# Third gate's product inside the key selection, and selected values streamed past stationary probabilities

**Profile.** One profiled execution on the slowest core, in us unless ns is written; L12 is line 12 of the kernel. 1 busy time (PEld: TensorE's weight loads), 2 busy tenths in 40 slices (PEclk: granted clock), 3 DMA queues, 4 the chain that ended last, 5 costly groups with the idle time before them and its releaser, 6 DMA issues. The chain is left out here.

```text
span 6515.0 us, 58079 instructions
## 1 busy us (share of the span) xinstructions
PE 5121.9 (79%) x19738; PEld 3109.6 (48%) x19738; DVE 2479.3 (38%) x5046; ACT 1071.1 (16%) x2064; POOL 116.8 (2%) x133
## 2 busy tenths in 40 slices
PE   7766759971887689998987667599618876899989
PEld 3343423640555656663444434136415556566633
DVE  0187550759632111113102874507586321111131
ACT  0011200034222110000010112000342221100000
POOL 0000000010000000000000000000100000000000
PEclk9867779985996579999997677799859965799999
DMA  3167561110011211101021675610100112110010
GB/s 105 33 206 245 179 201 44 34 53 3 11 66 62 100 42 62 36 20 67 31 84 43 204 248 169 205 47 19 53 13 1 66 62 100 48 65 30 18 67 31
DMA packets 362506, 516.78 MB, mean 79 GB/s; under 512 B 151021, under 2 KB 172078, under 8 KB 358024
## 3 DMA queue, kind: packets, MB, share of 16 engines
q1 hardware_dynamic: 283864, 426.94, 20.0%
q0 software_dynamic: 4608, 83.89, 3.2%
q10 hardware_dynamic: 73728, 2.13, 0.6%
HBM read 492.84 MB, written 25.17 MB: 80 GB/s over the span
## 5 line engine op out<-in xcount | busy, mean ns | idle before, releaser
L1809 PE MATMUL PS<-xT,wg 128*128 128x344 f32 x2304 | 694.1, 454 | 13.0 <-DMA Y<-in_w_a_dram 13.0
L1809 PEld LDWEIGHTS PS<-xT,wg 128*128 128x128 f32 x2304 | 439.8, 191 | 243.2 <-DMA Y<-in_w_a_dram 13.2
L378 PE MATMUL PS<-pf_w,xT 128*128 128x512 f32 (+3 forms) x1152 | 424.4, 521 | 10.8 <-DMA pf_w<-in_w_in_dram 10.8
L378 PE MATMUL PS<-pi_w,xT 128*128 128x128 f32 (+7 forms) x1440 | 311.3, 370 | 13.0 <-DMA pi_w<-in_w_in_dram 13.0
L1651 DVE SCALAR_TENSOR_TENSOR cv<-uT,cwT,cv 128x1024 f32<-128x1024 f32 x240 | 307.7, 1282 | 6.1
L378 PEld LDWEIGHTS PS<-pf_w,xT 128*128 128x128 f32 (+1 forms) x1152 | 196.8, 196 | 219.9 <-issue 208.8
L955 PE MATMUL PS<-vga,Pda 128*8 128x512 f32 x768 | 142.8, 831 | 157.8 <-DMA vga<-in_cache_fox_kv_dram 154.1
L378 PE MATMUL PS<-pu_w,xT 128*128 128x512 f32 (+1 forms) x576 | 256.4, 604 | 11.5 <-DMA pu_w<-in_w_in_dram 11.5
L378 PEld LDWEIGHTS PS<-pi_w,xT 128*128 128x128 f32 (+1 forms) x1440 | 214.4, 199 | 91.2 <-issue 66.9
L1907 PE MATMUL PS<-wo,mT 128*128 128x512 f32 (+1 forms) x576 | 251.3, 599 | 6.7 <-PEq L115 6.7
L554 PE MATMUL PS<-kT,fx_qz 128*128 128x512 f32 (+3 forms) x384 | 220.9, 698 | 44.0 <-DVE fx_nc L615 44.0
(11 more groups left out here) (452 smaller groups left out, 7530.3 us busy)
## 6 DMA issues: line engine op xcount, KB each, us to landing
kga<-in_cache_fox_kv_dram SPq DMA_DIRECT2D x384, 256.0 KB, 3.3
vga<-in_cache_fox_kv_dram SPq DMA_DIRECT2D x384, 256.0 KB, 4.3
kgb<-in_cache_fox_kv_dram SPq DMA_DIRECT2D x128, 256.0 KB, 3.4
vgb<-in_cache_fox_kv_dram SPq DMA_DIRECT2D x128, 256.0 KB, 4.2
wg<-in_w_in_dram SPq DMA_DIRECT2D x10, 2048.0 KB, 7.9
xt<-out_dram SPq DMA_DIRECT2D x16, 512.0 KB, 4.5
pf_w<-in_w_in_dram SPq DMA_DIRECT2D x4, 2048.0 KB, 9.9
LF<-in_cache_fox_logf_dram ACTq DMA_DIRECT2D x512, 4.0 KB, 1.6
```

The source lines that it names most:

```text
L378: ins = pe.matmul(PS[0:r, j % 4, 0:w], xT[:, k, cols(t)], wb[c % 2][:, k, 0:w], start=(k == 0), stop=(k == KT - 1))
L1809: ins = pe.matmul(PS[:, 2 * (j % 4), 0:TC], wg[q % 2][:, k, fs], xT[:, k, ts], start=(k == 0), stop=(k == KT - 1))
```

**Old kernel.**

- median of 2 runs: 6496.43 us (6490.61 to 6502.26)
- profiled execution: 6516.65 us, span 6515.0 us
- TensorE matmuls: 5121.9 us busy, 79% of the span
- VectorE / ScalarE: 2479.3 us (38%) / 1071.1 us (16%)
- matmuls of 344 columns (L1809): 694.1 us for 2304 instructions
- values of the first mixer's decoding, 8 stationary columns, 512 streamed (L955): 142.8 us for 768 instructions
- first layer: first threshold step: about 1463 us
- first layer: "gb" weights issued: 1884.8 us
- first layer: first gathers of "conv", of "gc": 2031.9, 2261.2 us
- first layer: output of first and last request in "conv": 2129.4, 2258.4 us
- first layer: output of first and last request in "gc": 2377.9, 2414.1 us
- gathers of 4 MB in these stages, issue to landing: 13.4 to 25.6 us, median 16.0
- TensorE idle for `gb_w`, for `gc_w`, both layers: 40.1, 41.3 us

**Reference program.**

```python
# per layer; x is (1, 1024, 1024) for the prompt, (8, 1, 1024) for the requests
ga, gb, glu, gc, mg, ... = split(x @ w_in)          # gc: 512 columns of w_in
# mixer B: an indexer picks k keys per query (256 of 1024 in the prompt, 256 of 4097 per request)
sc  = sum_h relu(qi_h . ki) * wi_h ; idx = top_k(sc, k)
s   = (q . k_sel) * 64**-0.5                        # 8 query heads, 2 key/value heads of 64
yb  = softmax(s) @ v_sel
# mixer C: GLU, causal convolution of width 31, LayerNorm, SiLU
yc  = silu(layer_norm(conv(a * sigmoid(g)) + b))
ua, ub, uc = (ya*silu(ga)) @ w_a, (yb*silu(gb)) @ w_b, (yc*silu(gc)) @ w_c
m   = sigmoid(mg[0]) * ua + sigmoid(mg[1]) * ub + sigmoid(mg[2]) * uc
```

**Change tried.** Five things change. The kernel's product for the third gate leaves its own stage: its weights are loaded into `Y` during the scoring of `index_prompt`, and 24 pieces of 4 matmuls (8 instructions of 344 columns) are issued, one per threshold step, behind that step's counting product; ScalarE copies each finished 344-column group out of PSUM at the head of every second step, before it waits for that step's threshold. The old stage becomes `gate_conv`, which only takes the SiLU, turns the convolution's output and multiplies. The decoding attention takes the probabilities (8 columns) as the stationary operand and streams 128 value columns past them, in four groups of PSUM partitions; four copies by ScalarE and one product with a picking matrix add the groups up. The stages carry 1, 4 and 3 requests in place of 2, 4 and 2. The gather of the "gb" stage waits for that stage's weights. `yc` is allocated early and lent as a weight buffer and as page buffers.

```diff
@@ index_prompt @@
                 def _(sp):
                     W_.end("sp", sp)
+                    sp.dma_start(wg, io["w_in"][l, :, GC:GC + W].rearrange("(k p) n -> p k n", p=P)) \
+                        .then_inc(S("ix_gw"), 16)
...
                         W_.upto("pe", pe, B0 * (j + 1) // J)
+                    pe.wait_ge(S("ix_gw"), 16)
+                    pe.wait_ge(S("ix_relu"), J)
+                    for n in range(2 * len(gates)):
+                        W_.upto("pe", pe, B0 + n + 1)
+                        f, t = gates[n // 2]
+                        if n % 2 == 0 and n >= 4:
+                            pe.wait_ge(S("ix_gout"), n // 2 - 1)
+                        for k in range(4 * (n % 2), 4 * (n % 2) + 4):
+                            ins = pe.matmul(PS[:, n // 2 % 2, 0:TC], wg[:, k, f * P:(f + 1) * P],
+                                            xT[:, k, t * TC:(t + 1) * TC], start=(k == 0), stop=(k == KT - 1))
+                        if n % 2:
+                            ins.then_inc(S("ix_gate"), 1)
...
                     for i in range(STEPS):
+                        if i % 2 == 0 and i >= 2:
+                            f, t = gates[i // 2 - 1]
+                            act.wait_ge(S("ix_gate"), i // 2)
+                            if i == 2:
+                                act.wait_ge(S("id_turn"), DB * 4 + 1)
+                            act.copy(yc[:, f, t * TC:(t + 1) * TC], PS[:, (i // 2 - 1) % 2, 0:TC]) \
+                                .then_inc(S("ix_gout"), 1)
                         act.wait_ge(S("ix_t"), i + 1)
@@ dsa_decode @@
                 def pool(eng, k):
                     if k == 0:
+                        if weights:
+                            eng.wait_ge(S(weights), 16)
                         load(eng, 0)
...
                 def values(eng, i):
                     eng.wait_ge(S("dd_r1"), i + 1)
-                    eng.matmul(PS[:, 7, OUT + H:OUT + 2 * H], ones[:, :], r1[:, :], start=True, stop=True)
                     for q in range(NG):
                         v = kv[i % 2][:, q, P:2 * P] if q < NPG else kvn[i % 2][:, P:2 * P]
-                        ins = eng.matmul(PS[:, 7, OUT:OUT + H], v, Pd[:, q, :], start=(q == 0), stop=(q == NG - 1))
+                        s_ = slice(32 * (q % 4), 32 * (q % 4) + H)
+                        ins = eng.matmul(PS[s_, 7, VAL:VAL + P], Pd[:, q, :], v, start=(q < 4),
+                                         stop=(q == NG - 1 if q % 4 == 0 else q >= NPG - 4))
                     ins.then_inc(S("dd_av"), 1)
+
+                def joined(eng, i):
+                    if i == 0:
+                        eng.wait_ge(S("dd_pick"), 1)
+                    eng.wait_ge(S("dd_u"), 4 * (i + 1))
+                    eng.matmul(PS[:, 7, OUT + H:OUT + 2 * H], ones[:, :], r1[:, :], start=True, stop=True)
+                    eng.matmul(PS[:, 7, OUT:OUT + H], Uv[:, :], pick[:, :], start=True, stop=True) \
+                        .then_inc(S("dd_o"), 1)
...
+                        for g in range(4):
+                            eng.copy(Uv[32 * g:32 * g + H, :], PS[32 * g:32 * g + H, 7, VAL:VAL + P]) \
+                                .then_inc(S("dd_u"), 1)
@@ gate_conv, in place of project("gc") @@
+                    for t in range(NT + 1):
+                        r = rows(t)
+                        if t >= 2:
+                            pe.wait_ge(S("gt_out"), t - 1)
+                        for f in range(4):
+                            ins = pe.transpose(PS[:, t % 2, f * P:f * P + r], Y[0:r, t, f * P:(f + 1) * P],
+                                               ident[0:r, 0:r])
+                        ins.then_inc(S("gt_turned"), 1)
+                        W_.at("pe", pe, t + 1, NT + 1)
...
+                    for f in range(4):
+                        act.activation(yc[:, f, :], yc[:, f, :], ACT.Silu).then_inc(S("gt_silu"), 1)
...
+                        dv.tensor_tensor(yc[:, :, cols(t)], src, yc[:, :, cols(t)], ALU.mult).then_inc(S("gt_out"), 1)
@@ layer @@
                         project("gb", l, xT, [gate(GB, Y, G8[1][:, :], y[1])],
-                                bg=dsa_decode(l, pend, oa, DSA_B[0], "a"))
+                                bg=dsa_decode(l, pend, oa, DSA_B[0], "a", "gb_first3"))
                         conv(l, cv, ud, cwT, cb, Y, dsa_decode(l, pend, oa, DSA_B[1], "b"))
-                    y.append(sb(c, "yc", [P, 4, TOK]))
-                    project("gc", l, xT, [dict(cols=[(GC, W)], func=ACT.Silu, mid=times(Y), turn=full, out=to(y[2]))],
-                            bg=dsa_decode(l, pend, oa, DSA_B[2], "c"))
+                    y.append(yc)
+                    gate_conv(yc, Y, dsa_decode(l, pend, oa, DSA_B[2], "c"))
@@ requests per stage @@
-        DSA_B = [[0, 1], [2, 3, 4, 5], [6, 7]]
+        DSA_B = [[0], [1, 2, 3, 4], [5, 6, 7]]
```

More of the change, by code:

```diff
@@ L257, in _, with project @@
                         act.copy(xT[:, 4:8, cols(t)], src(t, 1)).then_inc(S("x_out_a"), 1)
-        def project(name, l, xT, chunks, bg=None):
+        def project(name, l, xT, chunks, bg=None, second=None):
             jobs = [(c, t) for c in range(len(chunks)) for t in range(NT + 1)]
@@ L293, in project @@
             with stage() as c_:
-                wb = [sb(c_, f"{name}_w{i}", [P, KT, 512]) for i in range(min(2, len(chunks)))]
+                wb = [sb(c_, f"{name}_w{i}", [P, KT, 512]) for i in range(1 if second is not None else min(2, len(chunks)))]
+                if second is not None:
+                    wb.append(second)
                 tmp = [sb(c_, f"{name}_t{i}", [P, 512]) for i in range(3)]
@@ L1037, in program, with index_prompt @@
         OFF = [P * b * (b + 1) // 2 for b in range(NT + 1)]
-        def index_prompt(qT, kiT, wi, pen, bg):
+        def index_prompt(l, xT, Y, yc, qT, kiT, wi, pen, bg):
             jobs = [(b, h) for h in range(H) for b in range(2, NT)]
@@ L1055, in index_prompt @@
                 J = len(jobs)
+                wg = Y[:, :, :].rearrange("p t n -> p (t n)")[:, 0:KT * 512].rearrange("p (k n) -> p k n", k=KT)
+                TC = TOK // 3
+                gates = [(f, t) for f in range(4) for t in range(3)]
                 block = c.enter_context(nc.Block())
@@ L1189, in _, with index_decode @@
                     W_.end("dv", dv)
-        def index_decode(l, pen):
+        def index_decode(l, pen, yc):
             IG = 8
@@ L1203, in bg @@
             def bg(c):
-                kp = [sb(c, f"kp{i}", [P, NPG, DH]) for i in range(R)]
+                kp = [yc[:, :, :].rearrange("p f t -> p (f t)")[:, i * NPG * DH:(i + 1) * NPG * DH]
+                      .rearrange("p (g d) -> p g d", d=DH) for i in range(R)]
                 kpT = sb(c, "kpT", [P, 512])
@@ L1385, in index_decode, with dsa_decode @@
             return bg
-        def dsa_decode(l, pen, oa, bs, tag):
+        def dsa_decode(l, pen, oa, bs, tag, weights=None):
             PG = 4
@@ L1395, in dsa_decode @@
             OUT = NG * H
+            VAL = OUT + 2 * H
             START = 7
             def bg(c):
-                kv = [sb(c, f"kv{tag}{i}", [P, NPG, 256]) for i in range(2)]
+                kv = [sb(c, f"kv{tag}{i}", [P, NPG, 256]) for i in range(min(n, 2))]
                 kvn = [sb(c, f"kvn{tag}{i}", [P, 256]) for i in range(2)]
@@ L1405, in bg @@
                 Pd = sb(c, f"Pd2{tag}", [P, NG, H])
+                Uv = sb(c, f"Uv{tag}", [P, P])
+                pick = sb(c, f"dpick{tag}", [P, H])
                 m1, M, r1, rd = [sb(c, f"dd_{x}{tag}", [P, H]) for x in ("m1", "M", "r1", "rd")]
@@ L1431, in sp @@
                                         .then_inc(S("dd_q"), 16)
-                        load_new(eng, 1)
+                        if n >= 2:
+                            load_new(eng, 1)
                     i = (k - START) // NGR + 1
@@ L1438, in pool @@
                     if k == 0:
+                        if weights:
+                            eng.wait_ge(S(weights), 16)
                         load(eng, 0)
-                        load(eng, 1)
+                        if n >= 2:
+                            load(eng, 1)
                     k -= START
@@ L1493, in pe @@
                     if k % NGR == NGR - 1 and k >= NGR:
+                        joined(eng, k // NGR - 1)
                         eng.wait_ge(S("dd_y"), k // NGR)
@@ L1517, in act @@
                         eng.activation(Pd[:, :, :], Sk[:, :, :], ACT.Exp).then_inc(S("dd_exp"), 1)
+                    if k % NGR == NGR - 2 and k >= NGR:
+                        i = k // NGR - 1
+                        eng.wait_ge(S("dd_av"), i + 1)
+                        eng.wait_ge(S("dd_zero"), 4)
+                        if i >= 1:
+                            eng.wait_ge(S("dd_o"), i)
+                        for g in range(4):
+                            eng.copy(Uv[32 * g:32 * g + H, :], PS[32 * g:32 * g + H, 7, VAL:VAL + P]) \
+                                .then_inc(S("dd_u"), 1)
```

(46 more changed lines are left out.)

**After the run.** The edit saved 2.3% of the run time.

The changed kernel took 6354.85 us (median of 2 runs, 6354.06 to 6355.64) against 6496.43 us: a ratio of 0.9773 (95% interval 0.9754 to 0.9793), 141.6 us less. The forecast was 6428 us, 68 us less, with 6360 as its lower end.

A forecast was written before the change was run, and what follows sets the result against it. It took TensorE and its decoding chain as the bound around the change, VectorE in the threshold steps. Two layers of -72 + 38 gave -68 us, so 6428 us, range 6360 to 6480.

The forecast's parts named there:

- The price of a request's values: Decoding attention: 0.19 us per instruction, some 12.7 us per request before; 4 to 6 us after, plus 2 us for copies and joining.
- 15 us for conv's four requests: Conv stage: its four requests run at clock 0.50, and the stage was to lose 15 us per layer.
- The forecast's -40: Stage "gb", per layer: loses a request (about 27 us) and some 12 us of contention for its weights.
- The cost of the joining: Decoding attention: 2 us for the copies and the joining of a request's four groups.
- Moving the third gate's product: "gc" product, leaving its stage: 68.5 us of TensorE in the first layer, plus 21.4 us waiting for its weights.
- -17 in the last stage: Last decoding stage, per layer: 157 us to 140, without the product but with a third request, its gather exposed, lower clock.
- +38 in the steps: Threshold steps, per layer: ScalarE's counts wait for matmuls and copy, 1.9 or 4.2 us, twelve times; +23 to +50.
- The contention for gb's weights: Stage "gb": some 12 us per layer of contention for its weights was to go.
- the request that left: Stage "gb": one decoding request fewer, about 27 us less per layer.

**Why the forecast was too cautious.**

The main cause of the 141.6 us is the values of the decoding requests, and it is shown from both sides. With the streamed values alone the kernel before fell to a ratio of 0.9786; with everything but the streamed values it stayed at 1.0001. The whole change has 0.9773. In the conv stage, four requests at the lower clock, the values' products fell from 57.5 to 16.9 us busy, and the stage from 228.1 to 187.4 us.

- **The price of a request's values: the step that failed.** The values of a request are 33 products, 66 instructions, over its selected keys. The forecast took 12.7 us per request before, 4 to 6 after, and 2 us for the copies and the joining, and then put only 15 us for conv's four requests, even less than its own terms give (12.7 - 5 - 2 = 5.7, times four is 23). Measured: 14.4 us before (57.5 / 4), since the 0.19 us per instruction came from a stage with part of its time at full clock, where conv stood at 0.50 with 0.21. Measured after: 4.2 us. The mechanism was right; the term was mis-sized by more than half, -15 for -40.7 us.
- **The same term was missing from "gb".** The forecast's -40 there was one request less (27 us) and 12 us of contention, and nothing for the streamed values. With the streamed values alone and both requests left, gb was 14.5 / 22.5 us shorter. Put the other way, with the values alone put back the two layers of the changed kernel grew by 11.4 / 8.4 us in gb (one request), 37.9 / 38.5 in conv (four) and 30.7 / 30.9 in the last stage (three): 10 us per request, where the forecast's terms give 5.7.
- **The cost of the joining, taken as 2 us per request, was about 1.5.** ScalarE's four copies took 0.26 us each; in conv TensorE waited for them 3.6 us in all and the joining products took 2.3 us, for four requests.
- **Moving the third gate's product: forecast as a gain, measured as nothing.** The sum had -40 in gb and -17 in the last stage against +38 in the steps. Without the streamed values the profiled layers show gb -44.9 / -55.9, conv -2.8 / -2.2, the last stage +3.5 / +5.8, and the steps +49.7 / +47.7: +0.9 us over two layers. The 68.5 us of product left its stage, but a third request with its turns, scores and gather came in, at a lower clock (0.50 for 0.77). So the whole rest of the change paid in gb what it lost in the steps. The loss in the steps could be avoided: with ScalarE's copy a step later the whole change took 6253.64 us, against 6371.40 us for the streamed values alone, and so the rest is then worth some 118 us.
- **The cost in the threshold steps was foreseen, and sized too small.** ScalarE's copy at the head of every second step waits for products issued behind the counting product, and its counts start late. Forecast 1.9 us per copy at full clock and 4.2 at half, taken as +38 per layer (from the forecast's own start, lengths and slack the two come out as 1.7 and 4.0); VectorE waited 46.0 us over 12 copies, 3.8 each, and the steps grew by 47.3 us. The mean clock of the steps was 0.74, but the pieces that the copies waited for mostly ran at the lower level: in the first layer seven of the twelve took 4.9 us, the others 2.6 to 4.8. That this wait is the loss, and not TensorE's load, is shown by the copy a step later: 6253.64 us, a ratio of 0.9605, and steps of 119.3 us again.
- **The contention for gb's weights, taken as 12 us, and the request that left, taken as 27, came out near that.** With the gather issued at once the kernel took 6381.67 us (0.9807); the intervals of the two ratios overlap, but gb itself was 11.5 us longer in both layers: 7 us of waiting for weights in the first, and 4.6 us more of TensorE's busy time at a lower granted clock (0.90 for 0.95). That leaves 30 us for the request that left: gb took 135.5 us with two requests and the streamed values, and 105.1 us with one request and its gather issued at once.
- **Why streaming is fast.** With all products in one group the kernel took 6421.47 us (0.9869). At the lower clock one group takes 0.20 us per instruction, as long as the old form (0.21); four groups take 0.056. At a granted clock of 0.98 to 1.00 the three took 0.109, 0.103 and 0.030 us. So at an equal clock the gain is the overlap of groups. In the run with one group the clock rose to full in the middle of a request's values, and the first request of conv took 9.76 us for 64 instructions where the old form took 13.80 and four groups 3.60; about half of the gain came by this other way.

The Trainium skill, page "TensorE: Matmul & The Clock Gate", Part 3 (Packing small matmuls), says that small products whose outputs stand at different groups of 32 PSUM partitions run at the same time, and gives 2.38 times for three such groups. The trace agrees on the mechanism, with 0.20 / 0.056 = 3.6 times for four groups.

**What to carry to other kernels.**

Price a product at the clock of the stage where it runs, and check a stage's term against the sum of its parts before adding it up. A product whose stationary operand is wide and whose stream is narrow can be turned round, and it pays when the outputs can be spread over four partition groups. Work moved into another engine's idle time must also be fetched out of it without a wait: a consumer that stands at the head of a tight loop should take what was finished a whole turn earlier.

**What was not expected of the hardware.**

In the kernel before, the values of conv's first request kept TensorE busy for 14.2 us without a gap, and the granted clock stayed at 0.50, the lower of the two levels. In "gb" the clock even fell under them: it was 0.98 over their first 3 us and 0.50 from then to their end 8 us later, with TensorE's matmuls busy all the time. With the operands turned round and one group, the products of conv's first request stood at 0.50 for the first 5 us and at 0.96 for the next 5.2, and those of gb's request at 1.00 for all of their 7.2 us. And with the gate's copies a step later, the threshold steps had the same 192 gate instructions in 118 us in place of 165.5, at a clock of 0.85 in place of 0.74: with the waits gone from the loop, TensorE also ran more of it at full clock. Why the level fell and rose where it did is not shown.
